# A decoder layer on eight cores, its whole program laid in another order

## What was changed

The program is laid in a new order, and some steps are computed in another way. The stream becomes

```diff
-    for i in range(8):
-        order += ada(i)
-    order += [("w1", j // 4, j % 4) for j in range(8)]
-    for j in range(len(KV_BLOCKS)):
-        order.append(("kv", j, 0))
-        if j == PC_AFTER:
-            order += [("w1p", 0, i) for i in range(8)]
-    order += [("row", c, q) for c in range(len(ROW_CHUNKS)) for q in range(4)]
-    for i in range(8, 12):
-        order += ada(i)
+    order = ada(0, 0, 1, 2) + w1(0, 1) + ada(0, 3) + w1(2, 3, 4) + ada(1, 0, 1) + w1(5) + ada(1, 2, 3) + w1(6) + ada(2, 0, 1) + w1(7) + ada(2, 2, 3)
+    order += [("kq", 0, 0)] + ada(3) + [("kq", 1, 0)] + ada(4) + [("kq", 0, 1)] + ada(5) + [("kq", 1, 1)] + ada(6) + [("kq", 0, 2)] + ada(7)
+    order += [("kq", 1, 2), ("kq", 0, 3)] + [("iq", i, 0) for i in range(len(IQ_K))] + [("kq", 1, 3)]
+    order += row(0) + late(0) + row(1) + late(1) + row(2) + late(2)
+    order += [("w1p", 0, i) for i in range(4)] + late(3) + [("w1p", 0, i) for i in range(4, 8)] + row(3)
+    order += late(4) + ada(8) + late(5) + ada(9) + late(6) + ada(10) + ada(11)
+    order += row(4) + row(5) + row(6) + row(7)
     order += [("out", n, q) for n in range(4) for q in range(4)]
```

The input xT (4 MB) is loaded after the eighth tile of the stream, and the page gathers for the compression are issued first on GpSimd's queue. Eight key blocks are made by quarters of the contraction (four of the sixteen blocks of 128 rows of h), as soon as that quarter of h is modulated; ScalarE copies the first quarter out of its bank, VectorE adds the other three:

```diff
+            def key_quarter(g, q, hooks):
+                w = tile("kq", g, q)
+                pe.wait_ge(h_ok, 4 * q + 4)
+                for i, blk in enumerate(GROUPS[g]):
+                    n = made[0]
+                    b0 = 2 * (n % 2)
+                    if n < 2:
+                        pe.wait_ge(ge_ok, 2 * n + 2)
+                    else:
+                        pe.wait_ge(*block_taken(n - 2))
...
+                        for x in range(4):
+                            for f in range(2):
+                                last = mm(bank[b0 + f][:, 0:HALF], w[:, c0 + x * P:c0 + (x + 1) * P], hT3[:, 4 * q + x, halves[f]], start=(x == 0), stop=(x == 3))
+            def add_quarter(n):
+                for f in range(2):
+                    last = V.tensor_tensor(dst[:, halves[f]], bank[2 * (n % 2) + f][:, 0:HALF], dst[:, halves[f]], ALU.add)
+                last.then_inc(kq_d, 1)
```

In the sample's compression the position rows are a column of the moving operand, and their products of their own go; the squares of x are added up by VectorE:

```diff
-                        mm(bank[2 * kv + hb][:, 0:2 * NCS].rearrange("p (h c) -> p h c", h=2), w[:, x * 256 + hb * P:x * 256 + (hb + 1) * P],
-                           xt5[:, kv, s, :, p:p + NCS], start=(tap == 0), stop=(tap == 31))
-                    r = 32 * (tap % 4)
-                    last = mm(bank[4][r:r + 32, 0:256], peT[:, 64 * kv + tap:64 * kv + tap + 32], w[:, x * 256:(x + 1) * 256],
-                              start=(tap < 4), stop=(tap >= 28), tile_position=(0, r))
+                        last = mm(bank[2 * kv + hb][:, 0:256].rearrange("p (h c) -> p h c", h=2), w[:, x * 256 + hb * P:x * 256 + (hb + 1) * P],
+                                  xt5[:, kv, s, :, p:p + P], start=(tap == 0), stop=(tap == 31))
-                pe.wait_ge(sq_ok, k + 1)
-                for f in range(2):
-                    last = mm(bank[(5, 2)[f]][:, 0:HALF], ones, sqx[k % 3][:, halves[f]], start=(k == 0), stop=(k == KD - 1))
+                pe.wait_ge(sq_sum, KD - 1)
+                for f in range(2):
+                    last = mm(bank[4 + f][:, 0:HALF], ones, sqa[:, halves[f]], start=True, stop=True)
```

The index queries are made as rows (16 products of 284 columns) and turned. A row tile multiplies a compact copy hO of the core's own columns. The gate is spread over the rows by one product with the partial sums and one with the bias. The attention takes the silu row tiles between its steps (shown shortened), and the sample's value products keep the probabilities as weights, in four column groups:

```diff
+            qk(0)
+            row_tile(4, 0)
+            row_tile(4, 1)
+            qk(1)
+            row_tile(4, 2)
+            turn_p(0)
+            row_tile(4, 3)
+            qk(2)
+            row_tile(5, 0)
+            pv(0)
...
+            def add_values(n, weights, values, first, last_):
+                r = 32 * (n % 4)
+                return mm(bank[3][r:r + 32, 0:256], weights, values, start=first, stop=last_, tile_position=(0, r))
-                for i in range(NPG):
-                    mm(o, rest3[:, i, 384 + k * P:384 + (k + 1) * P], pT[:, 48 * i:48 * i + 32], start=False, stop=(i == NPG - 1))
+                for i in range(NPG):
+                    add_values(i, pT[:, 48 * i:48 * i + 32], rest3[:, i, 0:256], False, i >= 12)
```

More of the change, by code:

```diff
@@ new lines, in build @@
+        assert vnat_at + 4 * XL <= vnew_at and vnat_at + 4 * NPG * P <= vnew_at
+        hidS = [sb(f"hidS{kv}", P, 508, at=vst_at + kv * 4 * 520) for kv in range(2)]
+        cxS = sb("cxS", P, 512, at=vnew_at)
+        assert vnew_at + 4 * 512 <= ck_at
+        peT = sb("peT", P, P, at=cmp_at)
+        rs = [rs0, sb("rs1", P, TT, at=vst_at + 4 * 520)]
+        o, size = after(IH * P, 16, IH * P, T, T, T, T)
+        assert size <= 4 * 6 * T + 4 * 128
+        qdup = sb("qdup", P, IH * P, at=late_at + o[0])
@@ L532, in done, with ada @@
                 count[0] += 1
-            def ada(i, b, quarters=range(4)):
-                for q in quarters:
-                    w = tile()
+            def ada(i, b, *quarters):
+                for q in quarters or range(4):
+                    if q == 0 and i:
+                        pe.wait_ge(ad_ev, i)
+                    if q == 0 and i == 8:
+                        pe.wait_ge(rc_a, 4)
+                    w = tile("ada", ADA_CHUNKS[i], q)
                     for x in range(4):
@@ new lines, in index_rows, with turn_index_rows @@
+            def index_rows():
+                pe.wait_ge(ad_ev, 8)
+                for i, (k0, k1) in enumerate(IQ_K):
+                    w = tile("iq", i, 0)
+                    for k in range(k0, k1):
+                        last = mm(bank[6][0:NR, 0:IQ_W], hT3[:, k, own], w[:, (k - k0) * IQ_W:(k - k0 + 1) * IQ_W], start=(k == 0), stop=(k == KD - 1))
+                    done(last)
+            def turn_index_rows():
+                pe.wait_ge(iq_cp, 1)
+                pe.wait_ge(md_ok, 8)
+                pe.wait_ge(*block_taken(last_quarter(("ik", 0))))
+                for h in range(IH):
+                    tr(bank[7][:, h * NR:(h + 1) * NR], iqr[:, h * P:(h + 1) * P], con[0:NR, 0:NR])
+                mm(bank[7][0:ID, IH * NR:(IH + 1) * NR], con[:, K_FOLD:K_FOLD + ID], ikT[:, own], start=True, stop=True).then_inc(iq_t, 1)
@@ L677, in prompt_dots @@
+                mm(bank[6][0:32, 64:92], con[0:NR, K_S32:K_S32 + 32], sm[:, :], start=True, stop=True).then_inc(du_ps, 1)
             def prompt_dots(h):
@@ new lines, in late_block @@
+            def late_block(j, hooks):
+                n = made[0]
+                b0 = 2 * (n % 2)
+                w = tile("kv", j, 0)
+                pe.wait_ge(*block_taken(n - 2))
+                made[0] += 1
+                for k in range(KD):
+                    for step, *args in hooks.get(k, ()):
+                        step(*args)
+                    for f in range(2):
+                        last = mm(bank[b0 + f][:, 0:HALF], w[:, k * P:(k + 1) * P], hT3[:, k, halves[f]], start=(k == 0), stop=(k == KD - 1))
+                done(last)
@@ new lines, in row_tile @@
+            def row_tile(c, q):
+                n = NB if ROW_CHUNKS[c][0] == "bin" else NR
+                w = tile("row", c, q)
+                if q == 0:
+                    if c == 0:
+                        pe.wait_ge(ho_ok, 4)
+                    elif c == 4:
+                        pe.wait_ge(vt_ev, 5)
+                    else:
+                        pe.wait_ge(rc_a, c)
+                b = bank[4 if c < 4 else 7]
+                for x in range(4):
+                    k = 4 * q + x
+                    last = mm(b[0:n, 0:512], hO3[:, k, NB - n:NB], w[:, x * 512:(x + 1) * 512], start=(k == 0), stop=(k == KD - 1))
+                done(last)
@@ new lines, in _ @@
+            pe.wait_ge(cpad_ok, 1)
+            pe.wait_ge(s_con, 16)
+            ada(0, bank[6], 0, 1, 2)
+            compression(0, 0)
+            compression(0, 1)
+            ada(0, bank[6], 3)
+            compression(0, 2)
+            compression(0, 3)
+            ada_sum(0)
+            compression(1, 0)
+            x_sum()
+            ada(1, bank[6], 0, 1)
+            compression(1, 1)
+            bias_rows(0)
+            ada(1, bank[6], 2, 3)
+            bias_rows(1)
+            compression(1, 2)
@@ new lines, in _ @@
+            ada_sum(1)
+            bias_rows(2)
+            sample_keys()
+            ada(2, bank[6], 0, 1)
+            bias_rows(3)
+            compression(1, 3)
+            bias_rows(4)
+            sample_key_sum()
+            ada(2, bank[6], 2, 3)
+            key_quarter(0, 0, {0: [(ada_sum, 2)], 1: [(sample_values,)]})
+            ada(3, bank[6])
+            key_quarter(1, 0, {0: [(ada_sum, 3)]})
+            ada(4, bank[6])
+            key_quarter(0, 1, {0: [(ada_sum, 4)]})
+            ada(5, bank[6])
@@ new lines, in _ @@
+            row_tile(2, 0)
+            norm_sum(3)
+            row_tile(2, 1)
+            turn_rows(1, ((rt_q, 1),))
+            row_tile(2, 2)
+            norm_sum(4)
+            row_tile(2, 3)
+            late_block(2, {12: [(turn_rows, 2, ((rt_q, 2),))]})
+            for i in range(4):
+                prompt_compression(i)
+            late_block(3, {})
+            for i in range(4, 8):
+                prompt_compression(i)
+            row_tile(3, 0)
```

(179 more changed lines are left out.)

1386 lines of the change are left out of this document (714 added, 672 removed).

## The program it belongs to

```python
def prompt_layer(x, c, rel_a, rel_c, lw):
    P = prepare(x, c, norm_g, w_ada, b_ada, w_in, a_qnorm, a_knorm, c_qnorm, c_knorm)
    # prepare: mod = silu(c) @ w_ada + b_ada -> shift, scale, gate
    #          h = rms_norm(x) * (1 + scale) + shift;  h @ w_in -> q, six k/v kinds, gates, silu rows, index q and k
    kc, vc, ... = nsa_keyside(P['a_rows'], cmp_pe, cmp_w1, ...)   # compress: gelu((rows + pe) @ w1 + b1) @ w2
    # per block of queries: nsa_core (compressed + chosen blocks + window, gated), dsa_core (top 256 keys of an indexer)
    o_b = pool_mix(...)                                            # trailing means over 2, 4, 8, 16 rows
    y = finish(x, P['gate'], o_a, o_b, o_c, P['silu'], w_out)      # x + gate * ((o * silu(s)) @ w_out)
```

## The kernel as it stood

| | us |
|---|---|
| median of 3 runs | 852.44 |
| lowest and highest | 846.2, 864.87 |
| profiled execution, span of its slowest core | 846.7 |
| spans of the cores | 823.4 to 846.7 |
| TensorE matmul busy | 746.5 (88%) |
| VectorE busy | 311.8 (37%) |
| bytes moved | 160.79 MB, mean 190 GB/s |

### Profiler output for the unedited kernel

How to read it: one execution, slowest core, us unless ns; L and a number is a source line. 1 busy time by engine, 2 the same in 40 slices (tenths; PEclk the granted TensorE clock), 3 DMA queues, 4 the chain that set the end, 5 groups by cost and what they waited for, 6 DMA issues and landing times.

```text
span 846.7 us, 7634 instructions; the slowest of 8 cores (823.4 to 846.7 us)
## 1 busy us (share of the span) xinstructions
PE 746.5 (88%) x3240; PEld 418.0 (49%) x3240; DVE 311.8 (37%) x469; ACT 91.9 (11%) x234; POOL 82.0 (10%) x113
## 2 busy tenths in 40 slices
PE   0277779998999999999789999998999777899997
PEld 0033313465444448668478888832333223589432
DVE  0000252400000002599839999990024437610001
ACT  0022210001000002100012110011110003310000
POOL 1000015005200000000000701033000200000000
PEclk9769857887888899999999999999999988985999
DMA  9999969701991212121762842199999943780583
GB/s 286 331 341 343 341 232 319 254 1 38 129 191 51 100 50 69 40 79 71 239 211 98 270 141 99 52 280 292 306 307 298 299 147 105 255 287 11 211 299 127
DMA packets 25681, 160.79 MB, mean 190 GB/s; under 512 B 4181, under 2 KB 4517, under 8 KB 8831
## 3 DMA queue, kind: packets, MB, share of 16 engines
q1 hardware_dynamic: 18864, 135.86, 48.1%
q0 software_dynamic: 5776, 23.21, 10.9%
q10 hardware_dynamic: 1008, 1.23, 0.5%
HBM read 158.96 MB, written 4.17 MB: 193 GB/s over the span
## 4 chain that ended last, share of the span: by engine, by line
PE 78%; DMA 16%; DVE 3%; ACT 1%; issue 1%; SPq 0%; POOL 0%; DVEq 0%
PE bank L758 22%; DMA ring<-in_stream 14%; PE bank L795 12%; PE bank L630 9%; PE bank L964 6%; PE bank L633 5%; PE bank L540 4%; PE bank L583 3%; PE bank L582 3%; DMA sbias<-bias_rows 2%; PE bank L941 2%; PE bank L609 1%; PE bank L568 1%; PE bank L550 1%; PE bank L945 1%; PE bank L769 1%
## 5 line engine op out<-in xcount | busy, mean ns | idle before, releaser
L758 PE MATMUL bank<-hT,ring 128*128 128x258 f32 x832 | 187.1, 382 | 0.8 <-DMA ring<-in_stream 0.8
L758 PEld LDWEIGHTS bank<-hT,ring 128*128 128x128 f32 x832 | 156.0, 189 | 30.7 <-issue 6.6
L795 PE MATMUL bank<-ring,hT 128*68 128x512 f32 (+1 forms) x256 | 113.5, 600 | 4.5 <-DMA ring<-in_stream 4.5
L540 PE MATMUL bank<-ring,cpad 128*32 128x512 f32 x384 | 63.6, 758 | 58.5 <-DMA ring<-in_stream 32.0
L630 PE MATMUL bank<-xt,ring 128*128 128x254 f32 x256 | 83.3, 455 | 3.1 <-ACT sm L1055 2.6
L1361 DVE MAX8 st<-wrk 16x8 f32<-16x2052 f32 x32 | 73.2, 2288 | 1.1
L795 PEld LDWEIGHTS bank<-ring,hT 128*68 128x68 f32 (+1 forms) x256 | 35.9, 143 | 75.0 <-issue 68.6
L1362 DVE MATCH_REPLACE8 wrk<-st,wrk 16x2052 f32<-16x2052 f32 x32 | 72.6, 2270 | 0.0
L630 PEld LDWEIGHTS bank<-xt,ring 128*128 128x128 f32 x256 | 49.4, 215 | 38.1 <-issue 33.5
L964 PE MATMUL bank<-ring,siluT 128*68 128x512 f32 x128 | 55.1, 592 | 0.0
L540 PEld LDWEIGHTS bank<-ring,cpad 128*32 128x32 f32 x384 | 10.1, 122 | 84.4 <-DMA ring<-in_stream 42.7
(11 more groups left out here) (333 smaller groups left out, 638.9 us busy)
## 6 DMA issues: line engine op xcount, KB each, us to landing
ring<-in_stream SPq DMA_DIRECT2D x125, 1024.0 KB, 7.6
hT<-in_xT SPq DMA_DIRECT2D x4, 1032.0 KB, 34.9
wf<-in_w_first POOLq DMA_DIRECT2D x1, 3808.0 KB, 26.6
bias_repeated<-bias_rows POOLq DMA_DIRECT2D x1, 1728.0 KB, 24.8
bias<-bias_repeated POOLq DMA_DIRECT2D x12, 128.0 KB, 8.5
out_win_old<-in_win_rows POOLq DMA_DIRECT2D x1, 1016.0 KB, 29.6
xres<-in_x_own POOLq DMA_DIRECT2D x1, 544.0 KB, 5.1
out_y<-yrow SPq DMA_DIRECT2D x4, 136.0 KB
```

The lines of the kernel that those rows point to most:

```text
L540: last = mm(b[r:r + 32, 0:512], cpad[:, 32 * k:32 * k + 32], w[:, x * 512:(x + 1) * 512], start=(q == 0), stop=(q == 3), tile_position=(0, r))
L758: last = mm(bank[b0 + f][:, 0:HALF], w[:, k * P:(k + 1) * P], hT3[:, k, halves[f]], start=(k == 0), stop=(k == KD - 1))
L795: last = mm(bank[2 + c % 2][0:n, 0:512], hT3[:, k, TT - n:TT], w[:, x * 512:(x + 1) * 512], start=(k == 0), stop=(k == KD - 1))
```

## Forecast, written ahead of the run

TensorE was taken to bound the kernel, its matmuls filling 746.5 of 846.7 us. The sum 847 - 80 - 18 - 10 + 8 = 747 led to a forecast of 745 us, 8 times in 10 between 718 and 788.

## Timing with the edit

Faster: a run takes 9.5% less time than it did.

The kernel after takes 767.48 us, median of 4 runs (766.55 to 769.41), against 849.32 us before: a ratio of 0.905 with an interval from 0.899 to 0.911, 82 us less. The forecast of 745 us was 22 us too low and its range, 718 to 788, holds the time.

The account below looks back on a forecast made before the run.

Parts of the forecast that it names:

- the squares, 20 us to about 1: Sums of x squared: VectorE adds the squares, TensorE meets them twice instead of 32 times, 20.0 us to about 1.
- they might have been hidden: Slow case, 842 us: front stays data-bound, filling fails, the squares' 20 us were hidden already; slower given 0.03.
- Matmul time removed, about 80 us: TensorE's matmuls: position products 44.8 us, squares 20.0 to about 1, value products 12, modulation sums some 4; about 80 us.
- A start of 40 us, so that 18 of 58 idle us go: Kernel's front: five weight tiles and the 4 MB gather, 9 MB at about 300 GB/s; 18 of 58 idle us go.
- Arriving data no longer end the waits: Front: compression tiles, 10.4 us of TensorE each, among modulation tiles of 1.3 us, key quarters after, so data stop ending waits.
- The attention's idle time, 15 us in 85, would fall by 10: Attention stretch: TensorE idles 15 of 85 us; row tiles between its steps fill about 10.
- 8 us given back by quarters, bank waits and turns: Costs of the new order: VectorE's adding of quarters, bank waits and index turns give back some 8 us.

## Review

### Why the time fell by 82 us, and where the prediction missed 22

**The main cause is matmul time taken off TensorE, in a stretch where it is full.** The slowest core's matmuls fell from 746.5 to 628.9 us while its idle time rose from 100 to 137 us. More than half of the gain is one item: the position rows as a column of the operand that is streamed anyway, in place of 64 products of their own (128 records of the trace). Put back in the new kernel they cost 45 us (812.88 against 767.48 us). Taken away alone in the old order they gave 36 us between the profiled spans of the slowest cores, and 42 us on core 6, whose clock was nearly the same in both profiles and whose matmuls fell by 45 us.

**The squares of x count in the new order; in the old one no gain shows.** The prediction took the squares, 20 us to about 1, from the sum, and warned that they might have been hidden. Made sixteen times over in the new kernel, in a stretch in which TensorE works 78.8 of 80 us, their sums take 13 us more and cost 11 us (777.9 against 767.08 us, medians of the runs in which no die had a lower clock). Taken away in the old order, beside the position products, they brought nothing that shows: cores 4 to 7 end at 780.4 to 813.3 us with the squares gone and at 781.5 to 809.2 us with them. They lay there between tiles that TensorE waited for (core 6 was busy 58 of the 80 us from 60 to 140 us). The granted clock between 60 and 140 us was 0.62 to 0.68 on all cores without them and 0.83 to 0.85 with them, so of 17 us taken off core 6 its matmuls fell by 4.5 in all. This second half is thin: in each of the four runs without the squares one die had a lower clock, and cores 4 to 7 are the other die of the quickest. Both halves fit the reading that the order gains by putting compression work, at which TensorE is full, into the time of the modulation, so that the work removed there counts. The new order with the old work left in was not run, so what the order is worth by itself is not shown.

**The other 26 us** (82 less 45 and 11) were not tested. The rows have index keys from 24.1 to 7.8 us, the largest group of value products from 13.4 to 3.6, modulation sums from 13.8 to 7.9. Against them stand 37 us more of idle time. The compression's granted clock also rose from 0.80 to 1.00 on the core that was slowest before, but little of the gain can hang on that: core 5 of the kernel before had 0.94 from 127 to 296 us and 724.5 us of matmuls, and ended at 844.9 us, only 1.8 us ahead of core 0.

**The terms of the sum, one by one.**

- *Matmul time removed, about 80 us*: measured 117.6 us. The step was mis-sized by 38: the index keys in column groups were left out (16 us), and the clock was left at its old value, while the compression products fell from 455 to 391 ns each (24 us). Part of this is the core: before, two cores had 0.80 from 127 to 296 us, the six others 0.93 to 0.98 with 720 to 730 us of matmuls, so against those the fall is near 100 us.
- *A start of 40 us, so that 18 of 58 idle us go*: this step failed. The first compression product began at 61.2 us, and 54 us of the first 60 were idle. The estimate put 9 MB ahead of it, five tiles and the gather. The traffic of the first 60 us was 295 GB/s, 17.7 MB: eight tiles, the 4 MB of x and the constants shared the engines with the 4 MB of the gather. The Trainium skill's page "DMA: Bandwidth & Descriptors" says in its section on queues, rings and completion order that each DMA engine goes round between the queue rows that have work, a packet at a time. By that rule an early request has no right of way over what other queues send later. The trace agrees: with the stream held after six tiles, the wait fell from 35.9 to 17.2 us.
- *Arriving data no longer end the waits*: they did. Weight tiles held TensorE for 50 us over the span (44 us in the kernel before): 19.5 us in the first 25 us, 15.8 us between 140 and 320 us in key quarters, and 14.9 us between 320 and 570 us, of them 10.3 at the late modulation tiles near 555 us.
- *The attention's idle time, 15 us in 85, would fall by 10*: it is 22 us in 136. Row tiles filled TensorE, but top-key rounds on VectorE came ahead of scores that ScalarE and, through a copy of a row chunk, TensorE waited for (7.8 us in one wait).
- *8 us given back by quarters, bank waits and turns*: the core was idle for 26 us from 140 to 320 us and 29 us from 320 to 570 us, 55 together, where the old order from 180 to 677 us had 21. Of the 55, 31 are the weight tiles of the item above, 18 are waits for ScalarE and VectorE (turns, copies, additions), and 6 are gaps with no wait, 5 of them while GpSimd issued the gathers of the index keys.

So the time came within the range because two errors went against each other: 38 us too little removed, and some 57 us too little idle time left. That the sum came close is in part luck.

**Why the 18 us of the start could not simply be had.** With the stream held, the first wait was 19 us shorter and the end no earlier (lowest 772.49 us; with the later gathers too, 768.11 against 762.58). With the stream held alone, the slowest core's idle time fell by 17 us and its matmul time rose by 22. In the two profiles with the earlier start 14 of 16 cores had a granted clock of 0.80 to 0.84 between 60 and 140 us; in the four profiles that start at 61 us (the kernel after, the position products put back, the later gathers, the sixteen sums) all 32 cores had 1.00. By the cores that escaped it, it is the clock that takes the gain back: the two cores that kept 0.98 and 1.00 with the earlier start ended 14 us sooner than the same cores without it (734.6 and 744.5 against 749.1 and 758.4 us). Why the earlier start brings the lower clock on most cores was not settled. A core's own DMA load does not separate them: the two cores that kept the clock had shares of 0.73 and 0.77, the fourteen others 0.65 to 0.76.

**What keeps one die behind.** In the kernel after, cores 4 to 7 end at 751 to 766 us and cores 0 to 3 at 733 to 744 us. While GpSimd issues 16 gathers of 512-byte rows among the weight and x transfers, TensorE, ScalarE and the stream's queue slow down on cores 5 to 7 most of all (core 7 busy 11.1 of 20 us, 85 GB/s, against 18.5 us and 278 GB/s on core 1; core 4, at 15.9 us, hardly more than cores 0, 2 and 3 at 16.5 to 17.0). Sending them 45 us later moved the stretch with them and gave 5 us. The kernel before has the same stretch, on core 5 at 49 and 82 GB/s between 200 and 240 us, so it does not account for the 82 us. Why one die has it and the other not stays open.

### What to carry to other kernels

Work taken off the bounding engine is worth its time only where that engine is full: put it back, or multiply it, in the new place to see its worth, as the 11 us here and nothing in the old order show. Count what every queue sends before a first tile can start, not only its own bytes, and hold the rest back only if a run shows that the time reaches the end. Look at cores that escaped a lower clock before calling a change worthless: two such cores showed the 14 us that the slowest core did not. When work is spread so that all engines overlap, list for each step what stands ahead of it on its own engine: two rounds of a search placed before a score cost TensorE 8 us.

### What the runs showed of the hardware

The granted clock of TensorE was near 0.80, between its levels of 2.4 and 1.2 GHz, for long full stretches, on a pair of cores in the kernel before (127 to 296 us) and on 14 of 16 cores in the two profiles with the earlier start, and 1.00 for the same products on all 32 cores of four other profiles. The Trainium skill's page "TensorE: Matmul & The Clock Gate" tells under "Seeing it yourself" of a peak-current limiter that takes a whole die to 13/16 of the clock once three of its cores run dense matmuls. The size agrees with 0.80 to 0.81. The rest does not agree: with dense matmuls on all cores the clock was 1.00 on all of them from 60 to 140 us, and in the kernel before, cores 0 and 1 had 0.80 where cores 2 and 3 of the same die had 0.97 and 0.98.

In the old order, with the products of the squares removed, the granted clock between 60 and 140 us was 0.64 on core 6 in place of 0.84, the products left there were longer, and 54 fewer records saved 3 us.

While 16 row gathers were issued from GpSimd, TensorE and ScalarE slowed on cores of one die and hardly on the other, down to 85 GB/s, with gaps of 2 us between matmuls that wait for no data; moved 45 us later, the gathers took the stretch with them.
